# Gated layers: the previous unit's transposition, state products and value products stand one level later

## The diff under test

In the next unit, the turn moves from behind level `pos` 0 to behind `pos` 1, the state products from 2 to 3, the values from 4 to 5. VectorE's recurrence of the states and its gate tree for the following unit move from `pos` 3 to `pos` 4, `log_gate` from 2 to 3, the sum of the values from 4 to 5. ScalarE's copy of the turned keys and its three gate functions (`soft`) move from `pos` 0 to 1, a projection tile's copy from 1 to 0, the copy of the states from 2 to 3. The factors stay at `pos` 4 and the puts at `pos` 5 and 6. No instruction is added or taken away.

```diff
@@ pe_gla
                     pe_gated_level(pe, tally, U, pos)
                     pe_between(pe, tally, kinds, pos)
-                    if before is not None and pos == 0:
+                    if before is not None and pos == 1:
                         turned = pe_gated_turn(pe, tally, before, keys_ready)
-                    elif before is not None and pos == 2:
+                    elif before is not None and pos == 3:
                         pe_gated_states(pe, tally, before, turned)
-                    elif before is not None and pos == 4:
+                    elif before is not None and pos == 5:
                         pe_gated_values(pe, tally, before)
@@ act_gla
                     if pos == 0 and i:
+                        side_tile(2 * i - 1)
+                    if pos == 1 and i:
                         act_gated_turn(act, tally)
-                    if pos == 0 and i < 3:
+                    if pos == 1 and i < 3:
                         soft(i + 1, *gate)
-                    if pos == 1 and i:
-                        side_tile(2 * i - 1)
-                    if pos == 2 and i:
+                    if pos == 3 and i:
                         act_gated_states(act, tally)
-                    if pos == 4 and i:
-                        tally.passed("misc_done")
                     if pos == 4 and i < 3:
                         act_gated_factors(act, tally, after)
                         act_gated_other(act, tally, after)
...
                         act_put(act, tally, U, len(LEVELS) - 1 - pos, 2, toks, ms, done, read)
+                    if pos == 5 and i:
+                        tally.passed("misc_done")
@@ dve_gla
-                    if before is not None and pos == 0:
+                    if before is not None and pos == 1:
                         tally.passed("misc_done")
-                    elif before is not None and pos == 2:
+                    elif before is not None and pos == 3:
                         freed = misc_free[tally.take("misc_done")], tally.read("misc_done")
-                    elif before is not None and pos == 3:
+                    elif before is not None and pos == 4:
                         dve_gated_states(dve, tally, before, *freed)
-                    if after is not None and pos == 2:
+                    if after is not None and pos == 3:
                         log_gate(after)
-                    elif after is not None and pos == 3:
+                    elif after is not None and pos == 4:
                         dve_gated_tree(dve, tally, after)
-                    if before is not None and pos == 4:
+                    if before is not None and pos == 5:
                         sum_values(before)
```

## The computation

```
def gla_chunk_scan(q, k, v, log_g, state0, with_output):
    def step(state, inp):
        qc, kc, vc, gc = inp
        b = jnp.cumsum(gc.astype(jnp.float32), axis=2)
        b_last = b[:, :, -1:, :]
        new_state = (jnp.exp(b_last[:, :, 0, :])[..., None] * state
                     + jnp.einsum('bhsk,bhsv->bhkv', kc * jnp.exp(b_last - b), vc))
        ...
        diff = jnp.where(lower_tri, b[:, :, :, None, :] - b[:, :, None, :, :], -jnp.inf)
        a = jnp.einsum('bhtk,bhsk,bhtsk->bhts', qc, kc, jnp.exp(diff))
        o = (jnp.einsum('bhts,bhsv->bhtv', a, vc)
             + jnp.einsum('bhtk,bhkv->bhtv', qc * jnp.exp(b), state))
        return new_state, o
```

## Where the time went without the edit

| | |
|---|---|
| time, median of 3 runs | 3361.26 us (3360.56 to 3364.75) |
| profiled execution, time | 3363.77 us |
| profiled execution, span | 3361.9 us |
| PE busy | 3230.2 us (96%) |
| DVE busy | 1902.9 us (57%) |
| ACT busy | 1111.9 us (33%) |
| PE in the chain that ended last | 85% |
| mean granted clock | 0.982 |
| levels of the first gated layer | 1737.6 to 1870 us of the span |
| levels of the second gated layer | 2729.3 to 2830 us of the span |

### One profiled run, no edit

The page is one execution under the profiler, slowest core; times in us unless marked ns, Lnnn a source line. Parts: engine busy times, 40 slices in busy tenths (PEclk is TensorE's granted clock), DMA queues, the critical chain, the costliest instruction groups (busy, mean ns, idle before and its releaser), DMA issues.

```text
span 3361.9 us, 48824 instructions
## 1 busy us (share of the span) xinstructions
PE 3230.2 (96%) x18352; PEld 2826.2 (84%) x18352; DVE 1902.9 (57%) x2884; ACT 1111.9 (33%) x1515; POOL 128.6 (4%) x62
## 2 busy tenths in 40 slices
PE   6999999999999999999899999999999999999998
PEld 3899999888788877888688768999999877678887
DVE  7764442648866668884646574654432556753334
ACT  3421212345541233222533273311212343632223
POOL 7100000000000000000010000000000010000000
PEclk8999999999999999999899999999999999999999
DMA  7333331411123234553220112333331211123222
GB/s 263 133 128 123 125 131 56 150 63 39 38 94 92 83 127 174 190 198 113 78 76 32 45 45 75 106 139 118 126 112 63 90 46 56 45 75 106 94 92 96
DMA packets 102044, 339.09 MB, mean 101 GB/s; under 512 B 10407, under 2 KB 21543, under 8 KB 100488
## 3 DMA queue, kind: packets, MB, share of 16 engines
q1 hardware_dynamic: 83276, 300.96, 25.0%
q10 hardware_dynamic: 18620, 36.11, 3.1%
HBM read 322.88 MB, written 14.16 MB: 100 GB/s over the span
## 4 chain that ended last, share of the span: by engine, by line
PE 85%; DVE 9%; ACT 3%; issue 2%; DMA 1%; ACTq 0%; POOL 0%; DVEq 0%; SPq 0%; POOLq 0%
PE ps L454 64%; PE ps L500 7%; PE ps L1181 2%; PE ps L484 2%; PE ps L2209 1%; PE ps L2804 1%; PE ps L1124 1%; PE ps L2853 1%; PE ps L2830 1%; PE ps L2196 1%; DVE wr_lo L561 1%; PE ps L2437 1%; DVE xx_lo L848 1%; ACT wr_hi L551 1%; PE ps L1613 0%
## 5 line engine op out<-in xcount | busy, mean ns | idle before, releaser
L551 ACT ACTIVATE wr_hi<-raw 128x1024 fp32r<-128x1024 f32 x388 | 411.8, 1061 | 574.1 <-PE ps L454 514.9
L561 DVE TENSOR_TENSOR wr_lo<-raw,wr_hi 128x1024 fp32r<-128x1024 f32 x348 | 426.2, 1225 | 87.9 <-ACT wr_hi L551 57.0
L979 DVE TENSOR_TENSOR ff_raw<-ps,ff_gate 128x768 f32<-128x768 f32 (+1 forms) x88 | 72.6, 825 | 574.1 <-PE ps L454 570.0
L454 PE MATMUL ps<-xx_hi,wr_hi 128*128 128x512 f32 x960 | 379.3, 395 | 0.6 <-ACT ff_gate L928 0.5
L454 PE MATMUL ps<-xx_lo,wr_hi 128*128 128x512 f32 x960 | 376.9, 393 | 0.0
L454 PE MATMUL ps<-xx_hi,wr_lo 128*128 128x512 f32 x960 | 376.5, 392 | 0.0
L454 PE MATMUL ps<-xa_hi,wr_hi 128*128 128x384 f32 x1344 | 341.1, 334 | 0.4 <-ACT ff_gate L928 0.4
L454 PE MATMUL ps<-xa_lo,wr_hi 128*128 128x384 f32 x1344 | 340.9, 334 | 0.0
L454 PE MATMUL ps<-xa_hi,wr_lo 128*128 128x384 f32 x1344 | 340.9, 334 | 0.0
L609 DVE CUSTOM_DVE_ANT_0 ps<-raw,cb 128x1024 f32<-128x1024 f32 x240 | 295.4, 1231 | 53.2 <-DMA raw<-in_mod_stream 37.1
L454 PE MATMUL ps<-hid_hi,wr_hi 128*128 128x384 f32 (+1 forms) x1056 | 316.1, 353 | 3.9 <-DVE H L1043 2.2
(11 more groups left out here) (441 smaller groups left out, 5116.6 us busy)
## 6 DMA issues: line engine op xcount, KB each, us to landing
raw<-in_stream SPq DMA_DIRECT2D x392, 512.0 KB, 3.5
raw<-in_mod_stream SPq DMA_DIRECT2D x160, 512.0 KB, 4.6
hyena_k<-fst ACTq DMA_DIRECT2D x18, 256.0 KB, 4.9
hK<-hyena_k ACTq DMA_DIRECT2D x4, 1152.0 KB, 6.3
h_kept<-H ACTq DMA_DIRECT2D x2, 2048.0 KB, 9.3
cb<-in_cb ACTq DMA_DIRECT2D x3, 1024.0 KB, 7.5
H<-in_h ACTq DMA_DIRECT2D x1, 3072.0 KB, 12.9
h_kept<-H ACTq DMA_DIRECT2D x1, 3072.0 KB, 11.5
```

What stands on the lines that cost most here:

```text
L454: last = pe.matmul(gslot(slot)[:, col:col + n], w, rhs[part], start=(bi == 0 and pi == 0), stop=(bi == len(blocks) - 1 and pi == 2))
L551: act.activation(wr_hi[:, s, :], raw[:, s % RAW, :], ACT.Copy).then_inc(tile_hi, 1)
L561: dve.tensor_tensor(wr_lo[:, s, :], raw[:, s % RAW, :], wr_hi[:, s, :], ALU.subtract).then_inc(tile_lo, 1)
L979: dve.tensor_tensor(parts(ff_raw[:, q, :], with_ctx), gparts(slot, with_ctx), parts(ff_gate[:, q, :], with_ctx), ALU.mult).then_inc(slot_f ...
```

## Timing with the edit

New time over old: 1.0063, so slower.

The changed kernel takes 3380.38 us (3377.84 to 3385.8, 5 runs) against 3360.56 us (3355.68 to 3364.75, 5 runs): ratio 1.0063, 95% interval 1.005 to 1.0077. It is 19.8 us slower, about twice what was forecast, and beyond the stated range.

A forecast was written before the change was run, and what follows sets the result against it. It took TensorE to bound the stretch, so the change could only move waits. The terms 2 x 3.3 + 2 x 2.1 + 1.3 - 2.7 gave +9.4 us; forecast 3370.5 us, between 3364 and 3375, slower 0.70, same 0.23, faster 0.07.

The forecast's parts named there:

- this slot, this reader and this queue: Products of `pos` 6 take `pos` 5's PSUM slot, which ScalarE empties behind the next unit's factors, which wait for the tree.
- waits of 3.9 us in the second layer: Before `pos` 6 in two middle units: slot free after 11.2 us, wanted after 7.8 (7.3 without waits); each unit ends 3.3 later.
- 2.1 in the first: First layer, before `pos` 6: TensorE has 10.2 us against an estimated 12.4 for the slot; 2.1 us lost each, counted twice.
- The two waits of the last units for the widening: Before the last level of each layer's last unit, VectorE's widening queued behind the values' sum; the move frees about 2.7 us.
- 1.3 us in which the next gate's product waits for the same late put: Second layer's first unit: the next gate's product meets ScalarE's late put of `pos` 5, costing about 1.3 us.
- The strongest rival: ScalarE reaches the put of `pos` 5 in time; only removed waits count, about 3357 us; no chance of its own given.
- Sum: 2 x 3.3 + 2 x 2.1 + 1.3 - 2.7 = +9.4 us: Two middle units per layer (3.3 second, 2.1 first), second layer's first unit 1.3, less 2.7 for freed widening waits.
- The short waits for masked puts: TensorE's waits at the second level, and before `pos` 5 in the second layer, should go: about 2 us.

## Looking back

### Why the prediction was right in its mechanism and wrong by half in its size

**The main cause.** The values moved behind `pos` 5, so the product of `pos` 6 takes the PSUM slot of `pos` 5, which ScalarE empties only behind the next unit's factors, and these start only after the tree that had moved one level later. TensorE so stands still four times, 13.5 us in all, and after each of these waits it runs at the lower of its two clock levels for a while, which costs 10.4 us more. With ScalarE's put moved ahead of the factors, and all else as changed, the kernel took 3359.4 us against 3359.8 before the change: all of the 19.8 us were gone.

**What the forecast had right.** It named this slot, this reader and this queue, and computed when the slot comes free. It expected waits of 3.9 us in the second layer (the slot free after 11.2 us, wanted after 7.3) and 2.1 in the first; measured were 4.2 and 2.5. The two waits of the last units for the widening, 2.7 us, did go. For the first unit of the second layer it expected 1.3 us in which the next gate's product waits for the same late put. There 1.2 us came, which is partly luck: only 0.5 us were this wait, and 0.7 us were one for VectorE's widening before `pos` 6 that the forecast did not have. The strongest rival, that ScalarE reaches the put in time, needed just what the change lacks, and becomes true when the put is moved ahead of the factors.

**The step that failed.** "Sum: 2 x 3.3 + 2 x 2.1 + 1.3 - 2.7 = +9.4 us" adds waits only, as if TensorE's work cost the same after a wait. The idle time grew by 12.0 us, near that sum: with the measured waits the same terms read 2 x 3.8 + 2 x 2.5 + 1.2 - 2.7, and a new wait of 0.9 us is added. The term that was missing, put at nothing, is the clock: the granted clock of the four stretches behind the waits was 0.54 to 0.65 where it had been 1.00, and they took 26.6 us instead of 16.2. TensorE had no gap over 0.3 us in the 14 us before it fell idle for 2.5 or 4.2 us; from 2782 to 2785 us, behind the first wait of the second layer, the granted clock was 0.50, the lower of the two levels, 1.2 instead of 2.4 GHz. It doesn't rest on the one trace: the mean granted clock of a whole execution was 0.978 to 0.981 in five executions of the changed kernel and 0.980 to 0.984 in 25 of the kernel before. That half of the loss comes from the idle time and not by chance is shown by giving TensorE values to form again in the place of the wait: 216 matmuls more made the kernel 10.5 us faster, with the clock of these stretches back at 1.00 and a mean granted clock of 0.982 to 0.984 in ten executions.

The Trainium skill, in "TensorE: Matmul & The Clock Gate", section "HAM oscillation — how this bites in real kernels", tells of a kernel in which every wait for a transfer re-throttles TensorE, so that the cost of coming back to the full clock is paid in each turn of the loop. The traces here agree, with a PSUM slot in the place of the transfer: all four waits were followed by a stretch at a granted clock of 0.54 to 0.65. The Trainium skill draws the waits of that kernel as about 3 to 5 us long; here two waits of 2.5 us were followed by the lower clock as well, and this measurement decides. The same page of the Trainium skill, in its section "Terms", puts the penalty at the throttled time times the lost share of the clock. By that page of the Trainium skill, an estimate from the granted clocks over the levels of the two layers: 0.05 less clock over their 289.2 us is 28.9 us at half clock, 0.02 less over the first layer's 152.3 us in the kernel before is 6.1, and half of the difference is 11.4 us; the growth in busy time that the rows show is 10.2 us, and that is what counts.

**A smaller miss.** The short waits for masked puts were expected to go, about 2 us; they went from 1.8 to 1.3 us only, and a new wait of 0.9 us came, as the last turn of the first layer waits for the widening.

**What the later recurrence costs when the values are put back.** With the values alone put back and recurrence and tree still one level later, the kernel took 3371.6 us, ratio 1.0034: the four long waits for ScalarE's put are gone, but the values wait six times for the recurrence, 9.1 us. So the position of the values is not the whole loss, and putting them back is not the cure; the order on ScalarE is. The tree could not be left a level earlier alone, since it overwrites the totals that the recurrence reads; that was not tried.

### What to carry to other kernels

When buffers are taken in strict turn, moving one product changes whose buffer every later product inherits: for each new pair, follow the reader's own queue back to what it waits for, and if that is an engine that was off the path, it may now be on it. When an engine's list holds an urgent short piece behind one that waits for others, try the two in the other order before moving anything else. And price a new wait of TensorE at more than its length: here 13.5 us of waits in four pieces of 2.5 and 4.2 us cost 10.4 us more in clock, while with the values put back 10.1 us of added idle time in pieces of at most 1.8 us came with 3.3 us more of busy time, none of it right behind a wait for the recurrence.

### What the runs showed of the hardware that was not expected

- Four waits of TensorE of 2.5 us (twice) and 4.2 us (twice) were all followed by a granted clock of 0.54 to 0.65 over the next 5 to 8 us, each costing 1.6 to 3.2 us. The longer waits did not cost more clock than the shorter ones. All five kernels also have a wait of 2.9 us (first layer) and one of 2.2 us (second layer) ahead of the norm; in all ten cases the granted clock of the next 8 us was 0.52 to 0.79.
- A shorter wait is not always harmless and not always harmful: in the kernel before, a wait of 1.7 us ahead of the last unit's `pos` 6 was followed by a granted clock of 0.73 (first row below, the next six microseconds), while after the waits of 1.4 us with the put moved ahead the second layer ran at 1.00 throughout, and after five waits of 1.5 to 1.8 us with the values put back it stayed at 1.00 for 6 us or more.
- The clock also fell where TensorE had not stood still: in the kernel before it was at 0.66 from 1804 to 1809 us (second row), with no wait over 0.3 us in the 65 us ahead. What made it fall there stays open; such stretches come and go from kernel to kernel.

```profile
1867.70:1874.00 6.30, 6.28 (x42) 0.73 0.00 1
1804.00:1809.00 5.00, 5.00 (x30) 0.66 0.00 0
```
- Work added in front of a late release can be cheaper than nothing: 216 matmuls more, 10.5 us less.
